# The column sums of nine modulation groups: from TensorE's sums and transposes to VectorE's 32x32 transpose

## What was changed

In the nine groups VectorE transposes each sum in blocks of 32x32 and adds along the rows of each block; that leaves four partial sums of each column, one in each quarter of the partitions. Four matmuls of TensorE, with a 128x32 weight that adds up the quarters, write the columns to the four quarters of bank 7, and VectorE adds the bias. In `ffn0` all of this stands in one place, behind the next to last tile of the last product, in `gmlp` behind the second tile of the last product; ScalarE's copy, the step "rows" and bank 6 fall out of these groups. Two groups that are not among the nine (`gmlpz`, `ffn0z`) keep the old way.

```diff
-_VZ = _V[:2] + [("rows2", 6, "A")] + _V[2:3] + [("cols2", 7, "D")] + _V[3:]
+_VZ = _V[:3] + [("cols2", 7, "D")] + _V[3:]
...
-_DOWN0M = _DOWN0[:1] + _ROWS + _COLS + _DOWN0[1:]
+_DOWN0M = _DOWN0[:10] + _COLS + _DOWN0[10:]
...
-_DOWN0S = _DOWN0[:8] + _ROWS + _DOWN0[8:10] + _COLS + _DOWN0[10:]
+_DOWN0S = _DOWN0[:13] + _COLS + _DOWN0[13:]
...
+        part_sums = bst[:, :, :, :].rearrange("p a b c -> p (a b c)")[:, 0:64].rearrange("p (v n) -> p v n", v=2)
+        sel32 = bst[:, 6:8, :, :].rearrange("p a b c -> p (a b c)")[:, 0:32]
...
+            def part_columns(phase, i, label, n, vectors):
+                sums = part_sums_v if phase == "vz" else part_sums
+
+                pe.wait_ge(small_done, sums_made(phase, i))
+                free(phase, i, label)
+                for q in range(4):
+                    src = sums[:, 0:vectors, 0:4 * n].rearrange("p v (j q) -> p q j v", q=4)[:, q]
+                    last = nc.tensor.matmul(bank[7][32 * q:32 * q + 32, 0:n * vectors].rearrange("p (j v) -> p j v", v=vectors),
+                                            sel32, src, start=True, stop=True, tile_position=(0, 32 * q))
+                last.then_inc(pe_step, 1)
...
-                    (1, 5): sums_2, (2, 5): lambda: mod_columns("vz", 0, 2, rbuf[:, 0, :], 7)})
+                    (2, 5): lambda: part_columns(phase, i, "cols2", 8, 2)})
...
-                    down(phase, i, CH, TILES0, act_hi0, act_lo0, ready, rows=rows, columns=columns)
+                    down(phase, i, CH, TILES0, act_hi0, act_lo0, ready,
+                         columns1=lambda: part_columns(phase, i, "cols0", 8, 2))
...
-                    down(phase, i, 7, TILES0, act_hi0, act_lo0, ready, rows1=rows, columns1=columns)
+                    down(phase, i, 7, TILES0, act_hi0, act_lo0, ready, after=TILES0 - 2,
+                         columns1=lambda: part_columns(phase, i, "cols0", 6, 2 if p < PIECES_MIXED else 1))
...
-                    mod_rows(phase, i, 0, rows1[:, 0:6] if p >= PIECES_MIXED else rows1[:, :], 6, begin)
...
                     products(4)
+                    group1_sum(p, 0)
+                    group1_sum(p, 1)
+                    group1_sum(p, 2)
+                    group1_sum(p, 3)
                     block0_lo(p + 1, 0)
                     drain0(p, 1, 0)
                     drain0(p, 1, 1)
-                    mod1_columns(phase, i)
                     for t in range(2, TILES0 - 1):
                         drain0(p, 1, t)
                         products(5, t - 2)
+                    add_part_bias(phase, i, "cols0", 1, 6 * i, 6, 2 if p < PIECES_MIXED else 1)
                     block0_lo(p + 1, 1)
...
                 split_lo(phase, i, k0 + 3)
+                if sums:
+                    sums()
...
                 for t in range(tiles):
                     drain(phase, i, 1, t, tiles)
+                    if t == 1 and columns:
+                        columns()
...
+            def part_sum(done, v, a, src, turned, sums=part_sums):
+
+                n = src.shape[1] // 32
+                dve.wait_ge(small_done, done)
+                nc.vector.transpose(turned, src).then_inc(small_done, 1)
+                dve.wait_ge(small_done, done + 1)
+                nc.vector.tensor_reduce(sums[:, v, a:a + n], turned.rearrange("p (n r) -> p n r", r=32),
+                                        mybir.AxisListType.X, ALU.add).then_inc(small_done, 1)
...
+                if n == 2:
+                    dve.wait_ge(mod0_used, KC)
+                    for v in range(2):
+                        part_sum(7 + 2 * v, v, 0, sums_v[v], stage[:, :, :].rearrange("p a b -> p (a b)"), part_sums_v)
                 split_lo(phase, i, 2)
...
+                    def group_sums():
+                        dve.wait_ge(mod0_used, KC * (p + 1))
+                        for v in range(2):
+                            part_sum(sums_made(phase, i) - 4 + 2 * v, v, 0, sums_g[v], stage[:, :, :].rearrange("p a b -> p (a b)"))
```

More of the change, by code:

```diff
@@ L523, in build @@
         lgh_ready = sem("lgh_ready")
-        lg_dve = sem("lg_dve")
+        small_done = sem("small_done")
         lg_act = sem("lg_act")
@@ L784, in build @@
         rows_g = vtok[:, 0, 2, :]
+        part_sums_v = rbuf[:, 0, 0:64].rearrange("p (v n) -> p v n", v=2)
         ws_hi = [act_hi0[:, h, 0:512] for h in range(2)]
@@ L790, in build, with sums_made @@
         ws_half = [wsT[:, 4 * h:4 * h + 4, :].rearrange("p a b -> p (a b)") for h in range(2)]
+        def sums_made(phase, i):
+            done = 11
+            if phase == "vz":
+                return done
+            if phase == "gmlp":
+                return done + 4 * (i + 1)
+            return done + 4 * (PIECES_A - 2) + 8 * min(i + 1, PIECES_MIXED) + 4 * max(0, i + 1 - PIECES_MIXED)
         block = keep.enter_context(nc.Block())
@@ L1202, in token_units, with down @@
                             between[q, t]()
-            def down(phase, i, k0, tiles, a_hi, a_lo, ready, late=None, rows=None, columns=None, rows1=None, columns1=None):
+            def down(phase, i, k0, tiles, a_hi, a_lo, ready, late=None, columns1=None, after=1):
                 for half in range(2):
@@ L1245, in down @@
                                 part(t, [0])
-                            if columns:
-                                columns()
                             for t in range(tiles):
@@ L1254, in down @@
                                     last.then_inc(pe_step, 1)
-                                    if t == 1 and columns1:
+                                    if t == after and half == 1 and columns1:
                                         columns1()
@@ L1258, in down @@
                                 last.then_inc(pe_step, 1)
[L1259 to L1262, removed]
             def down_blocks(phase, k0, order, a_hi, a_lo, ready, ln_phase=None, late=None, rows=None, columns=None):
@@ L1492, in _ @@
                 opening(7, (t,), range(3)).then_inc(pe_step, 1)
-            def sums_2():
-                pe.wait_ge(mod0_used, KC)
-                mod_sums("vz", 0, "rows2", 6, sums_v, WIDE_M0 // 2)
             for phase, i in V_PIECES:
                 token_units(phase, i, 0, "v", TILES0, {} if phase == "v" else {
-                    (1, 5): sums_2, (2, 5): lambda: mod_columns("vz", 0, 2, rbuf[:, 0, :], 7)})
+                    (2, 5): lambda: part_columns(phase, i, "cols2", 8, 2)})
             pe.wait_ge(const_in, N_CONST + 16 * 2)
@@ L1567, in ffn0 @@
                         last.then_inc(pe_step, 1)
[L1569 to L1576, removed]
-                def rows():
[L1579 to L1584, removed]
+                def rows():
+                    pe.wait_ge(mod_used, len(MOD1_SEQ))
+                    mod_sums(phase, i, "rows0", 6, [sum1(p), sum1(PIECES_F - 1, 1)], WIDE_M1 // 2)
                 def columns():
-                    if phase == "ffn0" and p >= PIECES_MIXED:
-                        column_sums("cols0", 7, 1)
-                        return
                     mod_columns(phase, i, 0, rows1, 7)
@@ L1923, in ffn0 @@
                     block0_hi(p + 1, 0)
-                    if p > PIECES_MIXED:
-                        act.wait_ge(dve_drain, drained(phase, i - 1, "cols0")[1])
-                    mod_rows(phase, i, 0, rows1[:, 0:6] if p >= PIECES_MIXED else rows1[:, :], 6, begin)
                     block0_hi(p + 1, 1)
@@ L2081, in _ @@
                 if n == 0:
-                    act.wait_ge(lg_dve, 1)
+                    act.wait_ge(small_done, 1)
                     nc.scalar.activation(lg[:, 3, :], lg[:, 2, :], ACT.Ln).then_inc(lg_act, 1)
@@ L2085, in _ @@
                 if phase == "vz":
-                    mod_rows(phase, i, 2, rbuf[:, 0, :], 6, step_of("v0", 0, "cols3"))
+                    act.wait_ge(mod0_used, KC)
                 split_hi(phase, i, 4, used_unit(phase, i, 2))
@@ L2127, in _ @@
                 if phase != "gmlpz":
-                    down_splits(phase, i, CH, copy if p else None)
+                    down_splits(phase, i, CH, None)
                 else:
@@ L2633, in ffn0, with down @@
                     split_lo("heads", 0, 1)
-            def down(phase, i, k0, tiles, then=None):
+            def down(phase, i, k0, tiles, then=None, sums=None, columns=None):
                 if phase not in ("heads", "ffn1a"):
@@ L2917, in product, with add_part_bias @@
                 last.then_inc(used, 1)
+            def part_sum(done, v, a, src, turned, sums=part_sums):
[5 more added lines that the diff above has]
+                                        mybir.AxisListType.X, ALU.add).then_inc(small_done, 1)
+            def add_part_bias(phase, i, label, layer, c, n, vectors):
+                dve.wait_ge(pe_step, step_of(phase, i, label))
+                src = bank[7][:, 0:n * vectors].rearrange("p (j v) -> p j v", v=vectors)
+                if vectors == 1:
+                    src = src.to_broadcast([P, n, 2])
```

(47 more changed lines are left out.)

## What the kernel has to compute

```python
sc = jax.nn.silu(c)
scc = jax.nn.silu(c_ctx)
for i in range(DEPTH):
    mod_l = sc @ ada_w[i] + ada_b[i]          # 1024 -> 6 * 1024
    sh1, s1, g1, sh2, s2, g2 = jnp.split(mod_l[:, None, :], 6, axis=-1)
    mod_c = scc @ ada_w[i] + ada_b[i]
    sh1c, s1c, g1c, sh2c, s2c, g2c = jnp.split(mod_c, 6, axis=-1)
    ...
```

## The kernel as it stood

| | before |
|---|---|
| median of three runs | 1934.29 us (1933.19 to 1934.34) |
| profiled execution: its time, its span | 1933.96 us, 1932.1 us |
| TensorE busy | 1921.8 us (99%), 9432 matmuls |
| VectorE busy | 1371.3 us (71%) |
| ScalarE busy | 674.7 us (35%) |
| GpSimd busy | 381.2 us (20%) |
| granted TensorE clock | 0.999 |

### One profiled run, no edit

The page is one execution under the profiler, slowest core; times in us unless marked ns, Lnnn a source line. Parts: engine busy times, 40 slices in busy tenths (PEclk is TensorE's granted clock), DMA queues, the critical chain, the costliest instruction groups (busy, mean ns, idle before and its releaser), DMA issues.

```text
span 1932.1 us, 24878 instructions
## 1 busy us (share of the span) xinstructions
PE 1921.8 (99%) x9432; PEld 1653.0 (86%) x9432; DVE 1371.3 (71%) x1977; ACT 674.7 (35%) x936; POOL 381.2 (20%) x364
## 2 busy tenths in 40 slices
PE   9999999999999999999999999999999999999998
PEld 6889899899889988998888888888888888888887
DVE  3756587698887777767887755754764787777778
ACT  2423122145323222331546225324413443434443
POOL 0300312313211222222310130130030037110004
PEclk9999999999999999999999999999999999999999
DMA  9623334345998998898596285366447525977656
GB/s 327 262 70 67 120 121 131 106 135 134 210 230 216 215 230 231 229 236 226 175 223 240 88 251 181 129 192 197 151 144 231 173 90 178 246 210 194 175 146 148
DMA packets 120419, 350.59 MB, mean 181 GB/s; under 512 B 17520, under 2 KB 30448, under 8 KB 115568
## 3 DMA queue, kind: packets, MB, share of 16 engines
q1 hardware_dynamic: 91200, 268.11, 40.9%
q0 software_dynamic: 27280, 77.08, 22.2%
q10 hardware_dynamic: 1824, 3.85, 0.6%
HBM read 296.01 MB, written 40.92 MB: 174 GB/s over the span
## 4 chain that ended last, share of the span: by engine, by line
PE 95%; POOL 1%; DMA 1%; DVE 1%; issue 1%; ACT 0%; SPq 0%; POOLq 0%; DVEq 0%; ACTq 0%
PE bank L1157 18%; PE bank L1159 18%; PE bank L1158 18%; PE bank L1195 4%; PE bank L1196 4%; PE bank L1197 4%; PE bank L1565 3%; PE bank L1564 3%; PE bank L1562 3%; PE bank L1626 3%; PE bank L1627 3%; PE bank L1624 3%; PE bank L1809 2%; PE bank L1808 2%; PE bank L1806 2%; PE bank L1468 1%
## 5 line engine op out<-in xcount | busy, mean ns | idle before, releaser
L2377 DVE TENSOR_TENSOR w_lo<-raw,w_hi 128x1024 fp32r<-128x1024 f32 x132 | 168.8, 1282 | 170.8 <-ACT w_hi L1832 170.6
L1832 ACT ACTIVATE w_hi<-raw 128x1024 fp32r<-128x1024 f32 x132 | 139.2, 1055 | 279.3 <-PE bank L1159 158.9
L1157 PE MATMUL bank<-w_hi,act_hi 128*128 128x512 f32 x504 | 198.2, 393 | 0.0
L1159 PE MATMUL bank<-w_hi,act_lo 128*128 128x512 f32 x504 | 196.4, 390 | 0.0
L1158 PE MATMUL bank<-w_lo,act_hi 128*128 128x512 f32 x504 | 196.3, 390 | 0.0
L1157 PE MATMUL bank<-hT_hi,w_hi 128*128 128x384 f32 (+2 forms) x544 | 191.8, 353 | 0.0
L1158 PE MATMUL bank<-hT_lo,w_hi 128*128 128x384 f32 (+2 forms) x544 | 190.8, 351 | 0.0
L1159 PE MATMUL bank<-hT_hi,w_lo 128*128 128x384 f32 (+2 forms) x544 | 190.8, 351 | 0.0
L1195 PE MATMUL bank<-w_hi,hT_hi 128*128 128x512 f32 x336 | 131.0, 390 | 0.0
L1196 PE MATMUL bank<-w_lo,hT_hi 128*128 128x512 f32 x336 | 130.8, 389 | 0.0
L1197 PE MATMUL bank<-w_hi,hT_lo 128*128 128x512 f32 x336 | 130.7, 389 | 0.0
(11 more groups left out here) (458 smaller groups left out, 4858.2 us busy)
## 6 DMA issues: line engine op xcount, KB each, us to landing
raw<-w_units_d SPq DMA_DIRECT2D x234, 512.0 KB, 4.6
mod<-mod_units_d SPq DMA_DIRECT2D x64, 384.0 KB, 4.5
wsum<-w_units_d SPq DMA_DIRECT2D x44, 512.0 KB, 4.5
raw<-weight_sums_d SPq DMA_DIRECT2D x32, 512.0 KB, 4.4
wsum<-w_units_d POOLq DMA_DIRECT2D x25, 512.0 KB, 7.9
wsum<-wsum POOLq DMA_DIRECT2D x19, 512.0 KB, 7.0
bv<-mod_units_d SPq DMA_DIRECT2D x16, 512.0 KB, 3.6
weight_sums_d<-w_units_d POOLq DMA_DIRECT2D x8, 1024.0 KB, 12.4
```

The lines of the kernel that those rows point to most:

```text
L1157: nc.tensor.matmul(out, s_hi, m_hi, start=first, stop=False)
L1159: return nc.tensor.matmul(out, s_lo, m_hi, start=False, stop=last)
L1832: nc.scalar.activation(halves_of(phase, k, i)[0], raw[:, s, :], ACT.Copy).then_inc(hi_done, 1)
L2377: tt(lo, raw[:, s, :], f32(hi), ALU.subtract).then_inc(lo_done, 1)
```

## On the chip

Change in run time: -0.54%.

The changed kernel took 1923.20 us (median of six runs, 1922.82 to 1923.85) against 1933.82 us (six runs, 1932.62 to 1934.34): 0.9946 of the time before, with a 95% interval of 0.9933 to 0.9959, 10.6 us less. In the later runs the kernel before took 1933.19 us (21 runs), which makes it 10.0 us.

A forecast was written before the change was run, and what follows sets the result against it. TensorE, busy for 99% of the span, was taken to bound the kernel; 11.0 us of its work goes and 4 us comes, net 7 us, with no new wait expected, giving 1927.5 us, range 1925.0 to 1931.2.

The forecast's parts named there:

- the saving of 7 us: Net gain on TensorE's path over the nine groups: 11.0 us of old work goes, 4 us of small products comes.
- together 11.0 us: TensorE's old sums and transposes: 4.3 us in three large groups, 3.3 and 3.4 us in the second network's six.
- 0.45 us a group: Likeliest cost on TensorE of four small products in each of nine groups, range 0.3 to 0.75 us; 4 us in all.
- no new wait: VectorE's added work fits idle time or delays a split wanted only microseconds later, so TensorE does not wait.
- 2 to 4 us were forecast: VectorE's two to four pairs of 128x384 in a second-network group; 4.35 us idle in a one-vector piece, less in two-vector ones.
- The rival of slow transposes: VectorE's 32x32 transposes at a third rate; TensorE waits about 1.5 us a group, near 1941 us; slower given 0.06.

## Looking back

### Why the prediction was right in direction and wrong in size

The prediction was 1927.5 us, with a range from 1925.0 to 1931.2 us; the kernel took 1923.2 us. The direction and the mechanism were right, and the saving of 7 us was too small by 3 to 3.6 us. Of that, 2.1 us lie in what goes from TensorE, 0.6 us in what comes, and the rest outside the nine groups.

**The main cause of the measured outcome** is TensorE's time at the nine groups. TensorE is busy for 99% of the span, and each group's visits stretched the row of large products by more than their replacement does. From group to group a gMLP piece went from 73.04 to 71.78 us and a piece of the second network from 63.21 to 62.24 us. The three large groups together gave 3.84 us (from the begin of the long products to the fourth group, in a second trace of either kernel), the six groups of the second network 5.9 us: 9.7 us of the 10.0 to 10.6 us. With TensorE's old work put back as dead work in the second network's groups alone, everything else as changed, the kernel took 1931.7 us, 8.5 us more. With the three large groups alone undone it took 1927.0 us, 3.8 us more.

**The step that failed: "together 11.0 us" for what goes from TensorE.** It added up the old instructions' own rows in the trace's chain of waits, 1.44 us in each of the three large groups and 1.11 or 1.12 us in each of the second network's six. By the periods and the visits' starts, in the second network a group really cost TensorE 1.36 us (0.98 us net and 0.38 us for what replaced it; the dead work put back took 1.38 us a piece). In the three large groups it cost 1.28 + 0.38 = 1.66 us. Together 13.1 us. The chain had printed most of the missing 2.1 us: the product behind the sums stands in it with 0.43 us and the one behind a block of the one-vector pieces with 0.34 us, where it usually takes 0.23, and these 0.20 us in six groups and twice 0.11 us in three, 1.9 us, were left out of the sum. The starts of the neighbouring large products show the whole displacement at once: for the sums 0.97 us, where the row says 0.78.

**The step "0.45 us a group" for what comes** was near: 0.38 us, 3.4 us in place of 4 us. That it was so near was in part luck. It was argued from six old instructions that took 0.56 us and from the number and width of the new ones, and their number was not the reason. With the eight small instructions of a group done twice in the same place the kernel took 1924.3 us, and the visit 0.44 us; two of them at a place cost 0.36 us. So nearly all of it is the price of the place. With the eight instructions of each group of the second network spread over four places the kernel took 1933.2 us, as long as the kernel before: 18 more places at 0.36 us, and 3.0 us in which TensorE came to the first place before VectorE's sums were made. That the four products stand together, behind the sums, is part of what the change is worth.

**The step "no new wait"** held. VectorE's transposes and reductions took 1.24 and 1.22 us for 128x1024 and 0.58 and 0.55 us for 128x384, near what its other operations of these sizes take (1.22 and 0.55 us), and TensorE waited on nobody once the first data had arrived. In the large and the one-vector groups VectorE's new work stands mostly in what was idle time ahead of a weight split. In the three two-vector groups of the second network, where 2 to 4 us were forecast, it takes 4.9 us where 2.55 us were idle; the first of these splits starts 2.4 us after ScalarE's half of it is done and no longer at once, and that was as harmless as forecast. The rival of slow transposes, at a third of the rate, did not come about.

**What the nine groups leave over** is 0.3 to 0.9 us. Either kernel has two traces. The first trace of the kernel before began its long products 0.9 us later than the changed kernel; its second trace did not (35.91 us against 35.81 and 35.77), so that varies from one execution to the next. But in both traces of the kernel before VectorE waited in the network's last piece for a modulation load that landed just before 913.07 us, 0.42 and 1.24 us. In the second trace TensorE lost 0.8 us to the weight split behind it; in the first it lost 0.33 us at a later wait for ScalarE, whose cause is not shown. With the start (0.86 and 0.14 us) and the nine groups (9.7 us) that makes 10.9 and 10.6 us between the traces of the two kernels, whose spans are 11.0 and 10.8 us apart. In both traces of the changed kernel the load was there, and TensorE had neither wait. With TensorE's old work put back VectorE's wait was there again (0.59 us); with the other three variants (the small products at four places, done twice, and the three large groups undone) it was not, the slowest of them included. So it goes neither with the kernel's time nor with one part of the change in a way that these runs settle, and whether the change removes it stays open.

### What to carry to other kernels

Price a small piece of TensorE's work inside a full row of products by how far it moves its neighbours' starts apart, not by its own row: the difference was 0.2 us a visit here, and it decided the sum. Count the places before the instructions: gather small products with narrow weights into one visit, and put it late enough that what they read is made. Work of this kind can go to an engine with idle time ahead of a wait, as 31 us did here, where the timeline shows a hole of that size, or where what stands behind it can come later: 4.9 us in a hole of 2.55 us cost nothing here.

### What the runs showed of the hardware

A visit with 128x32 weights in a row of 128x128 products cost 0.36 us with two small instructions, 0.38 us with eight and 0.44 us with sixteen. The record of TensorE's weight loads shows what happens at its two ends (timeline of the changed kernel):

```profile
575.74 0.19 PEld L1173 LDWEIGHTS bank<-w_hi,act_lo 128*128 128x128 f32 x1
576.28 0.16 PEld L1377 LDWEIGHTS bank<-bst 128*32 128x32 f32 x8 [0.35 <-issue]
576.46 0.19 PEld L1171 LDWEIGHTS bank<-w_hi,act_hi 128*128 128x128 f32 x1
576.57 0.19 PEld L1172 LDWEIGHTS bank<-w_lo,act_hi 128*128 128x128 f32 x1
```

Inside the row the load of a large weight runs ahead of its product: the one at 576.57 us belongs to the product at 576.80 us. The first narrow load starts with its product, at 576.28 us, after 0.35 us without a load, and the first large load behind the visit starts with its product too, at 576.46 us. That the load stood idle for 0.35 us and that a visit costs about as much is not the same thing: the starts of the products are 0.32, 0.18 and 0.34 us apart here, in place of twice 0.23 us. The three old transposes, with 128x128 weights, cost 0.33 us, 0.11 us each, and their first load, at 577.59 us in the kernel before, runs ahead of its product at 577.82 us. The Trainium skill, "TensorEngine Tiling (Array Packing)", Key Properties, says that changing the tiling mode drains TensorE; the trace agrees as far as it goes, in that no load ran ahead at either end of the visit. No row shows the drain itself. No run changed the width of the weight alone, so that the width is the reason is read from the rows and not shown by an experiment.

VectorE's 32x32 transpose of 4-byte elements ran at nearly the speed of its plain operations: 1.24 us for 128x1024 where a weight split takes 1.22 us, and 0.58 us for 128x384 where an addition takes 0.55 us.
